# A hybrid attention, pooling and mixture-of-experts block on one core: x transposed as it came, 1/rms put in behind the projections, and the indexer's projection by token tiles

## The diff under test

x is transposed as it came, so `hT` holds x times the gain, without 1/rms. 1/rms is made beside that and put in later: as a scale per token where k, v, the gates, the indexer's dots and head weights leave PSUM or are normed, and, where tokens lie along the free axis (the indexer's keys, the pool input), by a row `inv_row` that TensorE makes as ones times a diagonal. VectorE makes three of the four gain copies, ScalarE the last. The indexer's projection goes by token tiles and halves of the features, and its weights come in two transfers.

```diff
+        inv_row = put[:, :, :].rearrange("p a n -> p (a n)")
...
+        def inv_rms(tt):
+
+            return stats[:, 0, TT + tt:TT + tt + 1]
+
+        def inv_dot(tt):
+            return stats[:, 0, 2 * TT + tt:2 * TT + tt + 1]
+
+        def inv_iw(tt):
+            return stats[:, 0, 3 * TT + tt:3 * TT + tt + 1]
+
+        def eps_heads(tt):
+
+            return stats[:, 1, 2 * TT + 2 + tt:2 * TT + 3 + tt]
...
-                sp.dma_start(dst, src.rearrange("(k p) n -> p k n", p=P)).then_inc(block_in[i], 16)
+                src = src.rearrange("(k p) n -> p k n", p=P)
+                if i == B_IDX:
+                    sp.dma_start(dst[:, 0:KD // 2, :], src[:, 0:KD // 2, :]).then_inc(block_in[i], 16)
+                    sp.dma_start(dst[:, KD // 2:KD, :], src[:, KD // 2:KD, :]).then_inc(s["idx_late"], 16)
+                else:
+                    sp.dma_start(dst, src).then_inc(block_in[i], 16)
...
+            pool.wait_ge(s["inv_row"], 1)
+            for g in range(G):
+                nc.gpsimd.tensor_tensor(uT[:, g, :], uT[:, g, :], inv_row, ALU.mult).then_inc(pool_step, 1)
+                chain.n += 1
+            pool.wait_ge(pool_step, chain.n)
...
-                chain.link(nc.scalar.activation(work[:, 1 + 2 * tt:3 + 2 * tt, :].rearrange("p a n -> p (a n)"), xs[:, tt, :],
-                                                ACT.Square, accum_out=stats[:, 0, tt:tt + 1]))
+                nc.scalar.activation(work[:, 1 + 2 * tt:3 + 2 * tt, :].rearrange("p a n -> p (a n)"), xs[:, tt, :],
+                                     ACT.Square, accum_out=stats[:, 0, tt:tt + 1]).then_inc(s["x_ss"], 1)
+                act.wait_ge(s["x_ss"], tt + 1)
                 nc.scalar.activation(stats[:, 0, TT + tt:TT + tt + 1], stats[:, 0, tt:tt + 1], ACT.Sqrt,
                                      bias=eps[:, 0:1], scale=1.0 / D).then_inc(s["x_rms"], 1)
 
             act.wait_ge(s["vec_ok"], 2)
-            for tt in range(TT):
-                act.wait_ge(s["xT_ps"], 2 * tt + 2)
-                for j in range(4):
-                    k = 4 + j
-                    nc.scalar.activation(hT[:, k, tt * P:(tt + 1) * P], bank[2 * tt + 1][:, j * P:(j + 1) * P], ACT.Copy,
-                                         scale=vecs[:, V_G1 + k:V_G1 + k + 1]).then_inc(s["hT_act"], 1)
...
+            act.wait_ge(s["xT_ps"], 2 * TT)
+            for j in range(4):
+                k = 4 + j
+                nc.scalar.activation(hT[:, k, P:T], bank[2 * TT - 1][:, j * P:(j + 1) * P], ACT.Copy,
+                                     scale=vecs[:, V_G1 + k:V_G1 + k + 1]).then_inc(s["hT_act"], 1)
...
-            for r in range(2):
-                nc.scalar.copy(ikT[ID * r:ID * (r + 1), :], bank[5][0:ID, 0:T]).then_inc(s["idx_sb"], 1)
             act.wait_ge(s["iw_ps"], 1)
-            nc.scalar.mul(iw[:, :, :], bank[6][:, 0:TT * IH].rearrange("p (a h) -> p a h", a=TT), IH ** -0.5).then_inc(s["iw_sb"], 1)
-
-            def square_heads(n, src):
+            act.wait_ge(s["x_inv"], 3 * TT)
+            for tt in range(TT):
+                nc.scalar.activation(iw[:, tt, :], bank[6][:, tt * IH:(tt + 1) * IH], ACT.Copy, scale=inv_iw(tt)).then_inc(s["iw_sb"], 1)
...
-                nc.scalar.activation(head_ss[:, n, :], head_ss[:, n, :], ACT.Sqrt, bias=eps[:, 0:1],
+                nc.scalar.activation(head_ss[:, n, :], head_ss[:, n, :], ACT.Sqrt, bias=eps_heads(tt),
...
-                    nc.scalar.activation(dst, src, ACT.Relu, scale=ID ** -0.5).then_inc(s["relu_ok"], 1)
+                    nc.scalar.activation(dst, src, ACT.Relu, scale=inv_dot(tt)).then_inc(s["relu_ok"], 1)
...
-                nc.scalar.copy(v[:, tt, :], bank[2 + tt][:, :]).then_inc(s["v_sb"], 1)
+                nc.scalar.activation(v[:, tt, :], bank[2 + tt][:, :], ACT.Copy, scale=inv_rms(tt)).then_inc(s["v_sb"], 1)
...
-                                     ACT.Sigmoid).then_inc(s["gate_sb"], 1)
+                                     ACT.Sigmoid, scale=inv_rms(tt)).then_inc(s["gate_sb"], 1)
...
+            gain = vecs[:, V_G1:V_G1 + KD].rearrange("p (k a) -> p k a", a=1).to_broadcast([P, KD, P])
+            dve.wait_ge(s["vec_ok"], 2)
+
+            def scale_xT(tt, b):
+                dve.wait_ge(s["xT_ps"], 2 * tt + b + 1)
+                nc.vector.tensor_tensor(hT[:, 4 * b:4 * b + 4, tt * P:(tt + 1) * P], bank[2 * tt + b][:, :].rearrange("p (k t) -> p k t", k=4),
+                                        gain[:, 4 * b:4 * b + 4, :], ALU.mult).then_inc(s["hT_dve"], 1)
+
+            def invert_rms(tt):
                 dve.wait_ge(s["x_rms"], tt + 1)
-                chain.link(nc.vector.reciprocal(stats[:, 0, TT + tt:TT + tt + 1], stats[:, 0, TT + tt:TT + tt + 1]))
-                nc.vector.tensor_scalar(xn[:, tt, :], xs[:, tt, :], stats[:, 0, TT + tt:TT + tt + 1], None, ALU.mult).then_inc(s["x_norm"], 1)
-
-            dve.wait_ge(s["vec_ok"], 2)
-            for tt in range(TT):
-                dve.wait_ge(s["xT_ps"], 2 * tt + 1)
-                gain = vecs[:, V_G1:V_G1 + 4].rearrange("p (k a) -> p k a", a=1).to_broadcast([P, 4, P])
-                nc.vector.tensor_tensor(hT[:, 0:4, tt * P:(tt + 1) * P], bank[2 * tt][:, :].rearrange("p (k t) -> p k t", k=4),
-                                        gain, ALU.mult).then_inc(s["hT_dve"], 1)
+                chain.link(nc.vector.reciprocal(inv_rms(tt), inv_rms(tt)))
+                nc.vector.tensor_scalar(weight[:, tt, :], ident[:, :], inv_rms(tt), None, ALU.mult).then_inc(s["inv_diag"], 1)
+
+            scale_xT(0, 0)
+            scale_xT(0, 1)
             dve.wait_ge(s["ident_ok"], 1)
+            invert_rms(0)
+            scale_xT(1, 0)
+            invert_rms(1)
+            for tt in range(TT):
+                nc.vector.tensor_scalar(inv_dot(tt), inv_rms(tt), ID ** -0.5, None, ALU.mult).then_inc(s["x_inv"], 1)
+                nc.vector.tensor_scalar(inv_iw(tt), inv_rms(tt), IH ** -0.5, None, ALU.mult).then_inc(s["x_inv"], 1)
+                nc.vector.tensor_scalar(eps_heads(tt), stats[:, 0, tt:tt + 1], EPS / D, EPS * EPS, ALU.mult, ALU.add).then_inc(s["x_inv"], 1)
+            dve.wait_ge(s["inv_ps"], 1)
+            nc.vector.tensor_copy(inv_row, bank[7][:, 0:T]).then_inc(s["inv_row"], 1)
...
+            dve.wait_ge(s["idx_ps"], 2)
+            for r in range(2):
+                nc.vector.tensor_tensor(ikT[ID * r:ID * (r + 1), :], bank[5][0:ID, 0:T], inv_row[0:ID, :], ALU.mult).then_inc(s["ik_sb"], 1)
...
-                pe.wait_ge(s["x_norm"], tt + 1)
+                pe.wait_ge(x_in[tt], 16)
                 for b in range(2):
                     for j in range(4):
-                        mm = pe.transpose(bank[2 * tt + b][:, j * P:(j + 1) * P], xn[:, tt, (4 * b + j) * P:(4 * b + j + 1) * P], ident[:, :])
+                        mm = pe.transpose(bank[2 * tt + b][:, j * P:(j + 1) * P], xs[:, tt, (4 * b + j) * P:(4 * b + j + 1) * P], ident[:, :])
                     mm.then_inc(s["xT_ps"], 1)
-            pe.wait_ge(s["hT_dve"], TT)
-            pe.wait_ge(s["hT_act"], 4 * TT)
-            pe.wait_ge(s["vec_ok"], 2)
-
-
+
+            def index(dst, cols, tt, half, first):
+
+                w = block_w(B_IDX, W_IDX)
+                for k in range(half * KD // 2, (half + 1) * KD // 2):
+                    mm = pe.matmul(dst, w[:, k, cols], hT[:, k, tt * P:(tt + 1) * P], start=(first and k == 0), stop=(k == KD - 1), skip_group_check=True)
+                return mm
+
+            def index_all(tt, half):
+                for b in range(2):
+                    mm = index(bank[4][:, b * T + tt * P:b * T + (tt + 1) * P], slice(b * P, (b + 1) * P), tt, half, tt == 0 and b == 0)
+                if tt == TT - 1 and half == 1:
+                    mm.then_inc(s["idx_ps"], 1)
+                mm = index(bank[5][0:ID + IH, tt * P:(tt + 1) * P], slice(IH * ID, W_IDX), tt, half, tt == 0)
+                if tt == TT - 1 and half == 1:
+                    mm.then_inc(s["idx_ps"], 1)
+
+            pe.wait_ge(s["hT_dve"], 1)
             pe.wait_ge(block_in[B_IDX], 16)
-            w = block_w(B_IDX, W_IDX)
-            for b in range(2):
-                for k in range(KD):
-                    mm = pe.matmul(bank[4][:, b * T:(b + 1) * T], w[:, k, b * P:(b + 1) * P], hT[:, k, :], start=(k == 0), stop=(k == KD - 1))
-            mm.then_inc(s["idx_ps"], 1)
-            for k in range(KD):
-                mm = pe.matmul(bank[5][0:ID + IH, 0:T], w[:, k, IH * ID:W_IDX], hT[:, k, :], start=(k == 0), stop=(k == KD - 1))
-            mm.then_inc(s["idx_ps"], 1)
+            index_all(0, 0)
+            pe.wait_ge(s["hT_dve"], 2)
+            pe.wait_ge(s["idx_late"], 16)
+            index_all(0, 1)
+            pe.wait_ge(s["hT_dve"], 3)
+            index_all(1, 0)
+            pe.wait_ge(s["hT_act"], 4)
+            pe.wait_ge(s["consts"], 1)
+            pe.wait_ge(s["inv_diag"], TT)
+            for tt in range(TT):
```

(58 more changed lines are left out.)

## What the kernel has to compute

```python
def _rmsnorm(x, g):
    xf = xf * lax.rsqrt(jnp.mean(xf * xf, axis=-1, keepdims=True) + EPS)
    return (xf * g.astype(jnp.float32)).astype(x.dtype)
...
h = _rmsnorm(x, attn_norm_g[l])
proj = h @ w_in[l]                     # 1024 x 4420
q, k, v, iq, ik, iw, u, gates = jnp.split(proj, SPLIT_OFFSETS, axis=-1)
y_attn = _dsa_attention(q, k, v, iq, ik, iw, q_norm_g[l], k_norm_g[l])
#   q, k: _rmsnorm per head; dots = iq . ik * 64**-0.5
#   score = sum over 4 heads of relu(dots) * iw * 4**-0.5; top 64 keys a query
y_pool = _pool_mixer(u, pool_w[l], pool_b[l], pool_scale[l])   # trailing means of u
g_attn, g_pool = jnp.split(jax.nn.sigmoid(gates.astype(jnp.float32)), N_BRANCH, axis=-1)
merged = g_attn * (y_attn @ w_branch_attn[l]) + g_pool * (y_pool @ w_branch_pool[l])
x = x + merged.astype(x.dtype) @ w_out[l]
h2 = _rmsnorm(x, ffn_norm_g[l])
x = x + _moe(h2, ...)                  # 32 experts, 4 a token, each 1024x2048 and 1024x1024 weights
```

## Baseline

| | before |
|---|---|
| median of 3 runs | 1143.26 us |
| profiled execution, its time / its span | 1138.21 us / 1136.5 us |
| TensorE busy | 1084.6 us, 95% of the span |
| VectorE / ScalarE / GpSimd busy | 196.1 / 140.1 / 14.9 us |
| DMA, mean over the span | 381 GB/s, 432.49 MB |
| TensorE's granted clock, mean | 0.997 |
| chain that ended last | PE 64%, DMA (expert weights) 34% |

### One profiled run, no edit

The page is one execution under the profiler, slowest core; times in us unless marked ns, Lnnn a source line. Parts: engine busy times, 40 slices in busy tenths (PEclk is TensorE's granted clock), DMA queues, the critical chain, the costliest instruction groups (busy, mean ns, idle before and its releaser), DMA issues.

```text
span 1136.5 us, 11852 instructions
## 1 busy us (share of the span) xinstructions
PE 1084.6 (95%) x4926; PEld 424.7 (37%) x4926; DVE 196.1 (17%) x503; ACT 140.1 (12%) x287; POOL 14.9 (1%) x34
## 2 busy tenths in 40 slices
PE   7999999999999999999999999999999999999997
PEld 5474544633333333333333333333333333333332
DVE  1630011312211111111111111111111111111101
ACT  2114111201100011010000000000000000000001
POOL 0004000000000000000000000000000000000000
PEclk9999999999999999999999999999999999999998
DMA  9824526799999999999999999999999999999995
GB/s 348 319 107 148 217 78 252 285 414 431 426 428 427 428 429 426 430 428 429 428 428 428 429 428 428 429 427 430 428 429 428 427 430 428 429 428 430 428 424 206
DMA packets 42069, 432.49 MB, mean 381 GB/s; under 512 B 4268, under 2 KB 5824, under 8 KB 17344
## 3 DMA queue, kind: packets, MB, share of 16 engines
q1 hardware_dynamic: 40416, 431.26, 90.6%
q10 hardware_dynamic: 1632, 0.95, 0.3%
HBM read 431.14 MB, written 1.05 MB: 380 GB/s over the span
## 4 chain that ended last, share of the span: by engine, by line
PE 64%; DMA 34%; DVE 0%; issue 0%; ACT 0%; SPq 0%; DVEq 0%; ACTq 0%
DMA ring<-in_expert_w_dram 34%; PE bank L330 23%; PE bank L345 12%; PE bank L1036 9%; PE bank L354 4%; PE bank L1192 2%; PE bank L1172 2%; PE bank L320 2%; PE bank L291 2%; PE bank L336 1%; PE bank L1097 1%; PE bank L307 1%; PE bank L312 1%; PE bank L1026 1%; PE bank L1119 0%
## 5 line engine op out<-in xcount | busy, mean ns | idle before, releaser
L330 PE MATMUL bank<-ring,work 128*64 128x512 f32 x2048 | 450.3, 594 | 16.3 <-DMA ring<-in_expert_w_dram 16.2
L330 PEld LDWEIGHTS bank<-ring,work 128*64 128x64 f32 x2048 | 142.7, 137 | 321.6 <-issue 280.5
L345 PE MATMUL bank<-ring,work 128*64 128x512 f32 x1024 | 230.7, 597 | 17.3 <-DMA ring<-in_expert_w_dram 16.8
L345 PEld LDWEIGHTS bank<-ring,work 128*64 128x64 f32 x1024 | 73.0, 137 | 168.6 <-issue 134.3
L925 DVE TENSOR_SCALAR work<-bank 128x512 f32<-128x512 f32 x31 | 21.4, 692 | 458.0 <-PE bank L330 458.0
L1036 PE MATMUL bank<-ring 128*128 128x512 f32 x224 | 98.5, 594 | 0.0
L698 ACT ACTIVATE work<-work 128x512 f32<-128x512 f32 x31 | 19.5, 630 | 495.7 <-DVE work L925 495.7
L354 PE MATMUL bank<-work,putT 64*128 64x512 f32 x256 | 63.6, 615 | 1.4 <-ACT work L714 1.4
L376 DVE TENSOR_TENSOR work<-bank,vecs 128x512 f32<-128x512 f32 x32 | 22.1, 692 | 227.8 <-PE bank L307 226.7
L1036 PEld LDWEIGHTS bank<-ring 128*128 128x128 f32 x224 | 41.8, 190 | 48.4 <-issue 48.2
L291 PE MATMUL bank<-xn,pick 128*64 128x512 f32 x248 | 58.5, 592 | 0.0
(11 more groups left out here) (185 smaller groups left out, 448.2 us busy)
## 6 DMA issues: line engine op xcount, KB each, us to landing
ring<-in_expert_w_dram SPq DMA_DIRECT2D x190, 2048.0 KB, 41.9
ring<-in_w_in_dram SPq DMA_DIRECT2D x8, 2048.0 KB, 19.2
ring<-in_w_out_dram SPq DMA_DIRECT2D x2, 2048.0 KB, 7.8
ring<-in_expert_w_dram SPq DMA_DIRECT2D x3, 1024.0 KB, 42.9
ring<-in_w_branch_attn_dram SPq DMA_DIRECT2D x1, 2048.0 KB, 8.4
ring<-in_w_branch_pool_dram SPq DMA_DIRECT2D x1, 2048.0 KB, 7.8
ring<-in_w_in_dram SPq DMA_DIRECT2D x1, 1296.0 KB, 7.5
xs<-in_x_dram SPq DMA_DIRECT2D x2, 512.0 KB, 4.0
```

The source lines that it names most:

```text
L330: mm = pe.matmul(dst, hTe[:, at:at + SLOTS], w[:, col:col + BANK], start=(k == 0 and not bias_first), stop=(k == KD - 1 and bias_first), s ...
L345: mm = pe.matmul(ps_out[SLOTS * half:SLOTS * (half + 1), :], actT_e[:, at:at + SLOTS], w[:, col:col + BANK], start=(k == 0), stop=(k == KD ...
```

## A guess before measuring

TensorE's opening latency chain was taken to shift the end, set by expert-weight transfers that TensorE releases. Sum: 2.5 + 1.3 - 0.45 - 0.4 = about 3.0 us off, giving 1140.3 us, range 1137.5 to 1142.8.

## Timing with the edit

The kernel needs nearly the same time, 0.25% less.

| | before | after |
|---|---|---|
| median of 16 runs each | 1139.86 us (1137.68 to 1143.31) | 1137.35 us (1135.55 to 1140.26) |
| ratio of the medians, 95% interval | | 0.9975 (0.9964 to 0.9985) |
| profiled execution, its time / its span | 1138.21 / 1136.5 us | 1136.95 / 1135.1 us |
| TensorE busy | 1084.6 us | 1085.9 us |
| GpSimd busy | 14.9 us | 17.7 us |

What follows compares the result with a forecast made beforehand.

Steps and rivals of the forecast that it cites:

- That it reaches the end: Expert-weight transfers at the end: released one by one by TensorE, then gapless, so microseconds won at the start arrive nearly whole.
- The scalings further on: After the opening: they ride in evictions or are small work beside TensorE, with no term in the sum.
- The transposes and the wait: TensorE's opening: transposes start about 4.4 and end about 8.1, 2.5 us earlier; the 1.27 us wait for gain copies goes.
- the first half of the weights: Indexer's weights: first half there near 7.5 us, an estimate by bytes; the second before it is wanted near 10.8.
- The 1/rms products: Two products of 1/rms on a diagonal in TensorE's opening: four more records, about 0.45 us.
- The index product: Indexer's projection: 48 records of 256 columns become 96 of 128; no gain, perhaps 0.5 us of bubbles, 0.4 in the sum.
- The strongest way to be slower: Index product: weight loads not hidden behind 128-column streams, 96 records cost 0.108 us more each, about 1150 us; slower 0.09.

## Afterwards

### Why the prediction named the right path and missed the level and one term

**The main cause.** TensorE starts its chain earlier, and the end comes earlier by what is left of that. The transposes start at 4.24 us instead of 6.95 because they need only x, no longer square, root, reciprocal and scaled copy, and the indexer's projection (the index product) follows 0.09 us after them instead of 1.27. That is 3.89 us; 0.45 is paid for 1/rms on a diagonal and 1.38 in the index product, so the k product starts 2.06 us earlier (20.28 for 22.34). With the indexer's product put back as it was, k still starts at 20.95, 1.39 us earlier; with the tiles alone and x scaled first, at 21.41, 0.93 us earlier. So the transposes are the larger part in these traces, one of each; how soon the first weights land moved such starts by up to a microsecond. The two gains are not additive (2.32 for 2.06): these two hardly pay the slow start of the index product that is told below, 0.2 us at most.

**That it reaches the end: right.** The forecast was that time won at the start arrives nearly whole, though transfers of expert weights set the end, since TensorE releases them. The 2.06 us are still 1.94 at the first long wait for weights, at 570 us. With 13.74 us of extra products put in ahead of k, the expert loop and that wait came 12.98 and 12.96 us later for a k that came 12.99 later. In time the change is 2.5 us (ratio 0.9975, interval 0.9964 to 0.9985, that is 1.7 to 4.1 us, which holds the trace's 1.94 as well). The scalings further on were put at nothing; they cost the 0.1 us, where TensorE now waits for VectorE until 58.83 us.

**The transposes and the wait: right in size.** 2.5 us for earlier transposes and 1.3 for the wait behind them were forecast, 2.71 and 1.18 measured. The wait went by a narrow margin: the first half of the weights was put near 7.5 us and landed at 7.9, as the transposes ended. With TensorE kept busy ahead of x it landed at 8.9, and the index product waited for it. The 1/rms products were put at 0.45 and took 0.45.

**The index product: mis-sized.** It was to lose 0.4 to 0.5 us, and lost 1.38. The step that failed took 0.108 us a record from an attention product at 107 us and 0.224 for 256 columns from the old index product (0.2175 by starts, as the rows' durations overlap), both at full pace, and applied them to records that now come 3.9 us earlier. The first ten or so records of the changed index product took 0.2 us, the others 0.111, which is 1.2 us lost. Neither waiting for weights nor weight loads explains it: with TensorE kept busy on a product of no use from 1.58 us on, the same records took 0.112 us from the first, and the 16 transposes 2.38 us instead of 3.68. So the slow pace hangs on what TensorE did before. About half pace is what the lower of TensorE's two clock levels, 1.2 for 2.4 GHz, would give; that it is the clock is a reading of the pace alone, since the column of the granted clock says 1.00 in these stretches. The trace of before had it, too: the opening transposes took 3.68 / 16 = 0.23 us each, and eight of the same shape later only 0.12, as the next group starts 0.97 us behind them:

```profile
51.93 1.04 PE L1067 MATMUL bank<-ident,ring 128*128 128x128 f32 x8
```

How long it lasts is open: the first 72 records of the same index product took 9.16 us in the changed kernel, 8.65 in another execution of the same code up to there, and 8.06 with TensorE kept busy early.

The Trainium skill, on its page "TensorE: Matmul & The Clock Gate", under "What's actually happening", says that "the default state is throttled, and activity releases the throttle". The traces agree in pace: 0.23 against 0.12 us for the same transpose, and 3.68 against 2.38 us for the opening 16 with other products ahead of them.

**The strongest way to be slower did not happen.** It was that weight loads would not hide behind 128-column streams, 0.22 us a record. At full pace they hide: 0.113 us over all 96 records with the tiles alone.

**The level: wrong, and it put the time outside the range.** The forecast was 3.0 us off 1143.26, so 1140.3 in 1137.5 to 1142.8. The time was 1137.35. 2.5 us off is inside the forecast's own spread, but the step that took the median of three runs as the start failed: the kernel before has a median of 1139.86 over 16 runs, 3.4 us under that of the first three. The profile gave a sign of it: its own execution had taken 1138.21 us, below all three. The range was as wide as the doubt about the change, with nothing in it for the doubt about the level, and the runs of one kernel spread over 5.6 us.

### What to carry to other kernels

A projection is linear in each token, so a factor per token need not be ready before it: transpose and multiply the data as they land, and put the factor in where the result is evicted anyway. Before counting what an earlier start wins, look at the pace of the opening records against the same shapes later on: work that moves to the front may run at half pace, and here 1.2 of 3.9 us went that way. When weights stream behind compute, ask what releases the first transfers, and keep the doubt about the starting level apart from that about the change.

### What was not expected of the hardware

The granted clock also falls in the middle of some executions. In the run with six products of no use ahead of everything on TensorE, it fell behind the router's small products (columns: stretch, us, TensorE busy and its records, granted clock, DMA share, GB/s):

```profile
214.00:218.00 4.00, 3.00 (x21) 0.90 0.98 422
218.00:222.00 4.00, 4.00 (x14) 0.50 1.02 432
222.00:226.00 4.00, 4.00 (x16) 0.75 0.22 90
```

In the changed kernel the same stretches:

```profile
214.00:218.00 4.00, 3.00 (x25) 1.00 1.00 430
218.00:222.00 4.00, 4.00 (x21) 1.00 0.99 420
222.00:226.00 4.00, 4.00 (x22) 1.00 0.68 205
```

At 0.50 the gather of the first expert's tokens took 3.31 us instead of 2.10, by the timelines of the two:

```profile
216.72 3.31 PE L315 MATMUL bank<-pick,xn 128*128 128x64 f32 x16 [0.57 <-DVE pick L940]
```

```profile
216.87 2.10 PE L315 MATMUL bank<-pick,xn 128*128 128x64 f32 x16 [0.57 <-DVE pick L940]
```

Up to there that run was 0.15 us ahead, and at its first long wait for weights (573.11) it was 3.05 us behind. One fall of the clock at this place costs more than the whole change won. The run with the index product put back has it too (0.72 in 218 to 222 us), the other four profiles do not.

It also falls in the last expert, in four of the six profiles, the kernel before (0.67) and the changed one (0.66) among them. First the kernel before, then the run with the tiles alone, which keeps 1.00:

```profile
1120.00:1125.00 5.00, 5.00 (x16) 0.67 0.03 11
```

```profile
1120.00:1125.00 5.00, 5.00 (x26) 1.00 0.01 2
```

In the 5 us ahead of this TensorE was busy for 2.40 in both, so the same work brings the fall in one execution and not in another. The 32 products there took 8.71 us in the kernel before, 7.98 in the changed one and 7.04 at 1.00.

Whether such falls make the spread of the runs was not tried, but the mean granted clock of each run points that way: of the changed kernel's 16, the three at 0.994 and 0.995 took 1138.97 to 1140.26 us, the three at 0.998 1135.55 to 1136.95.

How soon the first weights land also differs between executions: the first half of the indexer's took 6.2 us from its issue in the changed kernel, 7.1 with TensorE kept busy early, 5.9 with the tiles alone and 5.7 with two more k products.
